# Gate rows from diagonal products instead of from summed partial rows, in a one-layer encoder

### What does this kernel compute?

```python
def reference(x, c, w_mod, b_mod, w_in, ..., w_out, ln1_g, ln1_b, w_up, conv_w, conv_b, w_down, ln2_g, ln2_b):
    c_act = jax.nn.silu(c)                      # c: (1, 2048), x: (1, 256, 2048), all float32
    mod = c_act @ w_mod[l] + b_mod[l]           # w_mod: 2048 x 12288
    sh1, sc1, gt1, sh2, sc2, gt2 = [m[:, None, :] for m in jnp.split(mod, 6, axis=-1)]
    h = x * (1.0 + sc1) + sh1
    proj = h @ w_in[l]
    # four mixers: RWKV-7, sparse attention with an indexer, band attention, retention
    mix = jnp.concatenate([y_a, y_b, y_c, y_d], axis=-1) @ w_out[l]
    x = _layer_norm(DEEPNORM_ALPHA * x + (1.0 + gt1) * mix, ln1_g[l], ln1_b[l])
    h = x * (1.0 + sc2) + sh2
    gate, up = _split(h @ w_up[l], (D_FF, D_FF))
    f = jax.nn.silu(_causal_dwconv(gate, conv_w[l], conv_b[l])) * up
    x = _layer_norm(DEEPNORM_ALPHA * x + (1.0 + gt2) * (f @ w_down[l]), ln2_g[l], ln2_b[l])
    return x
```

### What does the change do?

The gate rows are no longer made from the accumulators. All parts are reduced to columns in `MC`, with the bias in them. VectorE multiplies an identity matrix by a column of `MC`, four 128-column pieces at a time, and TensorE multiplies a matrix of ones by that diagonal tile, which gives the row on all partitions. Parts 4 to 9 are now summed up in their own order, so parts 8 and 9 (`sc2`) are the ones that are reduced late, ahead of the transposes of the first layer norm, and parts 10 and 11 are reduced behind up block 5. The two loads of bias rows and the addition on one partition are gone, and so is the bias of one in the evictions of the gate rows. On TensorE up block 6 and on VectorE up block 5 are written out, outside of the loops.

```diff
@@ buffers
-    GB2, ZT2 = sb("GB2", [P, D], 64), sb("ZT2", [P, 512], 76)
+    GB2, DGM2, ZT2 = sb("GB2", [P, D], 64), sb("DGM2", [P, 4, 512], 168), sb("ZT2", [P, 512], 76)
-    BROW, ZT1 = sb("BROW", [P, 2, MOD_W], 128), sb("ZT1", [P, 512], 136)
+    DGM1, ZT1 = sb("DGM1", [P, 4, 512], 128), sb("ZT1", [P, 512], 136)
@@ GpSimd
-            parts(6, MOD_PARTS - 2, -2)
-            parts(4, 6, 4)
-            b_row = lambda at: b_mod[0:1, at * P:at * P + D].rearrange("a (s n) -> a s n", s=2)
-            pool.wait_ge(at_y, 2)
-            pool.dma_start(BROW[0:1, :, :], b_row(GT1)).then_inc(brow_in, 16)
+            parts(4, MOD_PARTS - 2)
 
             pool.wait_ge(d_done, 1)
             pool.wait_ge(mod_done, MODS_IN)
             pool.memset(ACC2[:, :, :], 0.0).then_inc(zeroed, 1)
-            pool.wait_ge(zeroed, 3)
-            pool.dma_start(ACC2[0:1, :, :], b_row(GT2)).then_inc(brow_in, 16)
@@ ScalarE (GB1, and GB2 in the same way)
-                act.activation(GB1[:, nb * 512:(nb + 1) * 512], M[nb][:, :], ACT.Identity, bias=ONES[:, 0:1]).then_inc(gb_act, 1)
+                act.activation(GB1[:, nb * 512:(nb + 1) * 512], M[nb][:, :], ACT.Copy).then_inc(gb_act, 1)
@@ VectorE
-                at = slice(8 * m + 16, 8 * m + 24)
+                at = slice(8 * m, 8 * m + 8)
...
+            def gate_rows(col, dgm, nbs=range(4)):
+
+                for nb in nbs:
+                    dve.tensor_tensor(dgm[:, nb, :].rearrange("p (a n) -> p a n", a=4),
+                                      IDENT.unsqueeze(1).broadcast_to((P, 4, P)),
+                                      bc(MC[:, col + 4 * nb:col + 4 * nb + 4], (P, 4, P)), ALU.mult)\
+                       .then_inc(gb_dve, 1)
...
+                    if kind == "attention" and 13 <= a < 17:
+                        dve.wait_ge(mod_col, 6)
+                        gate_rows(GT1, DGM1, [a - 13])
...
-                if n == N0_OUT - 2:
-                    dve.wait_ge(brow_in, 16)
-                    dve.wait_ge(mod_done, MODS_IN)
-                    dve.tensor_tensor(ACC[0:1, :, :], ACC[0:1, :, :], BROW[0:1, :, :], ALU.add).then_inc(gb_dve, 1)
...
+            def two_parts(col):
+
+                dve.wait_ge(mod_sum, col // 8 + 2)
+                dve.tensor_tensor(MC[:, col:col + 16], M[3][:, 0:16], BMC[:, col:col + 16], ALU.add)\
+                   .then_inc(mod_col, 2)
...
-            dve.wait_ge(mod_col, 8)
+            two_parts(SC2)
+            dve.wait_ge(mod_col, MOD_PARTS - 2)
...
-            dve.wait_ge(brow_in, 32)
+            dve.wait_ge(zeroed, 3)
             up_block(0, False, len(EARLY))
             with dve.Fori(1, UP_MODS + 1) as i:
                 up_block(i, True)
-            with dve.Fori(UP_MODS + 1, N_UP) as i:
+            own[0], own[1] = n_own + OWN_UP * (UP_MODS + 1), None
+            up_block(UP_MODS + 1, False)
+            own[0], own[1] = n_own + OWN_UP * (UP_MODS + 2), None
+            two_parts(GT2)
+            dve.wait_ge(mod_col, MOD_PARTS)
+            gate_rows(GT2, DGM2)
+            with dve.Fori(UP_MODS + 2, N_UP) as i:
                 up_block(i, False)
@@ TensorE
-            def mod_reduce(m):
+            def mod_reduce(m, acc=ACC, at=0):
 
                 for q in range(8):
-                    ins = mm(M[3][:, q:q + 1], ACC[:, m % 2, q * P:(q + 1) * P], ONES[:, 0:1],
+                    ins = mm(M[3][:, at + q:at + q + 1], acc[:, m % 2, q * P:(q + 1) * P], ONES[:, 0:1],
                              start=True, stop=True)
                 ins.then_inc(mod_sum, 1)
...
-            def gate_rows(acc):
+            def gate_rows(dgm, done, banks):
                 for nb in range(4):
-                    mm(M[nb][:, :], ONES, acc[:, nb // 2, nb % 2 * 512:nb % 2 * 512 + 512], start=True, stop=True)\
-                        .then_inc(gb_pe, 1)
+                    pe.wait_ge(gb_dve, done + nb + 1)
+                    mm(banks[nb][:, :], ONES, dgm[:, nb, :], start=True, stop=True).then_inc(gb_pe, 1)
...
-            pe.wait_ge(gb_dve, 1)
-            gate_rows(ACC)
+            gate_rows(DGM1, 0, M)
             w_out_chunks(0, (6, 7))
             for b in range(1, N_OUT_BLOCKS):
                 w_out_chunks(b, range(CH_IN))
+            pe.wait_ge(mod_done, MODS_IN)
             pe.wait_ge(gb_act, 4)
+            for m in (8, 9):
+                mod_reduce(m, at=8 * (m % 2))
+
+            pe.wait_ge(mod_col, 10)
...
             pe.wait_ge(mod_done, MOD_PARTS * KT)
-            gate_rows(ACC2)
-            with pe.Fori(UP_MODS + 2, N_UP) as i:
+            for m in (MOD_PARTS - 2, MOD_PARTS - 1):
+                mod_reduce(m, ACC2, 8 * (m % 2))
+            up_block(UP_MODS + 2)
+            pe.wait_ge(mod_col, MOD_PARTS)
+            gate_rows(DGM2, 4, M)
+            with pe.Fori(UP_MODS + 3, N_UP) as i:
                 up_block(i)
```

More of the change, by code:

```diff
@@ L277, in encoder_layer @@
         mod_done, mod_sum, mod_col = sem("mod_done"), sem("mod_sum"), sem("mod_col")
-        brow_in = sem("brow_in")
         c_in, cf_in, x_in, prow_in = sem("c_in"), sem("cf_in"), sem("x_in"), sem("prow_in")
@@ L449, in _, with parts @@
                                wm6[:, t, 0:2, m * 512:(m + 1) * 512]).then_inc(mod_in[s], 16)
-            def parts(first, last, turn):
+            def parts(first, last):
                 with pool.Fori(first, last) as m:
                     for t in range(KT):
-                        pool.wait_ge(mod_done, m * KT + (turn * KT + t - RING + 1))
+                        pool.wait_ge(mod_done, m * KT + (t - RING + 1))
                         pool.dma_start(MODR[:, t % RING, :], wm[:, t, ds(m * MOD_W, MOD_W)])\
                             .then_inc(mod_in[t % RING], 16)
-            parts(6, MOD_PARTS - 2, -2)
-            parts(4, 6, 4)
-            b_row = lambda at: b_mod[0:1, at * P:at * P + D].rearrange("a (s n) -> a s n", s=2)
-            pool.wait_ge(at_y, 2)
-            pool.dma_start(BROW[0:1, :, :], b_row(GT1)).then_inc(brow_in, 16)
+            parts(4, MOD_PARTS - 2)
             pool.wait_ge(d_done, 1)
@@ L784, in _ @@
                     for nb in range(4):
-                        act.activation(GB2[:, nb * 512:(nb + 1) * 512], M[nb][:, :], ACT.Identity, bias=ONES[:, 0:1]).then_inc(gb_act, 1)
+                        act.activation(GB2[:, nb * 512:(nb + 1) * 512], M[nb][:, :], ACT.Copy).then_inc(gb_act, 1)
             for t in range(2):
```

### What does the profiler show before the change?

How to read it: one execution, slowest core, us unless ns; L and a number is a source line. 1 busy time by engine, 2 the same in 40 slices (tenths; PEclk the granted TensorE clock), 3 DMA queues, 4 the chain that set the end, 5 groups by cost and what they waited for, 6 DMA issues and landing times.

```text
span 1432.5 us, 23097 instructions
## 1 busy us (share of the span) xinstructions
PE 1331.2 (93%) x8833; PEld 1211.6 (85%) x8833; DVE 975.0 (68%) x1266; ACT 538.7 (38%) x765; POOL 158.4 (11%) x223
## 2 busy tenths in 40 slices
PE   1989879999899999997999999999999999999994
PEld 1878779889797677787999999999999998888883
DVE  5776787787779877658877787556555554545545
ACT  1000533332433434434444343534444453333331
POOL 4332111101011111002710100000000000000001
PEclk9899999999999999998999999999999999999997
DMA  9999875666567665763587877555565647665561
GB/s 358 385 384 374 299 274 166 221 189 199 160 203 265 214 198 207 278 202 105 172 278 254 303 249 256 176 170 183 176 188 164 204 152 228 245 195 191 183 199 59
DMA packets 142879, 318.98 MB, mean 223 GB/s; under 512 B 12142, under 2 KB 19680, under 8 KB 141792
## 3 DMA queue, kind: packets, MB, share of 16 engines
q1 hardware_dynamic: 114528, 213.23, 45.6%
q0 software_dynamic: 28288, 104.89, 21.0%
HBM read 315.98 MB, written 2.10 MB: 222 GB/s over the span
## 4 chain that ended last, share of the span: by engine, by line
PE 74%; DVE 14%; DMA 8%; issue 2%; ACT 1%; POOL 0%; DVEq 0%; SPq 0%; ACTq 0%; POOLq 0%
PE G L1377 65%; PE M L1377 8%; DVE ACC L836 5%; DMA MODA<-in_w_mod_dram 5%; DVE WLO L816 2%; DMA RAW<-in_w_in_dram 2%; DMA RAW<-in_w_out_dram 1%; PE M L1541 0%; ACT WHI L521 0%; DVE SC L1113 0%; DVE X L1361 0%; DVE X L1370 0%; DVE SM L1111 0%; PE M L1645 0%; DVE SM L1125 0%
## 5 line engine op out<-in xcount | busy, mean ns | idle before, releaser
L1377 PE MATMUL G<-HHI,WHI 128*128 128x256 f32 (+1 forms) x1744 | 503.8, 289 | 0.0
L1377 PE MATMUL G<-HLO,WHI 128*128 128x256 f32 (+1 forms) x1744 | 495.8, 284 | 0.0
L1377 PE MATMUL G<-HHI,WLO 128*128 128x256 f32 (+1 forms) x1744 | 495.7, 284 | 0.0
L1377 PEld LDWEIGHTS G<-HHI,WHI 128*128 128x128 f32 (+1 forms) x1744 | 336.4, 193 | 4.3 <-issue 3.7
L1377 PEld LDWEIGHTS G<-HLO,WHI 128*128 128x128 f32 (+1 forms) x1744 | 336.4, 193 | 0.5 <-issue 0.5
L1377 PEld LDWEIGHTS G<-HHI,WLO 128*128 128x128 f32 (+1 forms) x1744 | 335.9, 193 | 0.0
L816 DVE TENSOR_TENSOR WLO<-RAW,WHI 128x1024 fp32r<-128x1024 f32 x182 | 221.2, 1222 | 165.5 <-ACT WHI L521 161.8
L821 DVE TENSOR_TENSOR WLO<-RAW,WHI 128x1024 fp32r<-128x1024 f32 x174 | 217.6, 1270 | 140.1 <-ACT WHI L527 140.0
L521 ACT ACTIVATE WHI<-RAW 128x1024 fp32r<-128x1024 f32 x182 | 192.0, 1059 | 206.3 <-PE G L1377 168.5
L527 ACT ACTIVATE WHI<-RAW 128x1024 fp32r<-128x1024 f32 x174 | 179.9, 1054 | 185.2 <-PE G L1377 151.1
L836 DVE SCALAR_TENSOR_TENSOR ACC<-MODR,SM,ACC 128x1024 f32<-128x1024 f32 x118 | 150.7, 1277 | 17.2 <-DMA MODR<-in_w_mod_dram 14.7
(11 more groups left out here) (276 smaller groups left out, 1385.0 us busy)
## 6 DMA issues: line engine op xcount, KB each, us to landing
RAW<-in_w_up_dram SPq DMA_DIRECT2D x176, 512.0 KB, 4.4
MODR<-in_w_mod_dram POOLq DMA_DIRECT2D x160, 512.0 KB, 5.8
RAW<-in_w_in_dram SPq DMA_DIRECT2D x88, 512.0 KB, 5.9
RAW<-in_w_down_dram SPq DMA_DIRECT2D x88, 512.0 KB, 4.3
MODA<-in_w_mod_dram POOLq DMA_DIRECT2D x32, 512.0 KB, 13.8
RAW<-in_w_out_dram SPq DMA_DIRECT2D x32, 512.0 KB, 4.7
X<-in_x_dram SPq DMA_DIRECT2D x2, 1024.0 KB, 9.3
XR<-in_x_dram POOLq DMA_DIRECT2D x2, 1024.0 KB, 8.5
```

The lines of the kernel that those rows point to most:

```text
L1377: return pe.matmul(out_, l, r, start=start, stop=stop, skip_group_check=True)
```

### How long did it take before?

| what | value |
|---|---|
| time, median of 3 runs | 1434.29 us (1432.62 to 1437.16) |
| time of the profiled execution, and its span | 1434.29 us, 1432.5 us |
| TensorE busy | 1331.2 us, 93% |
| VectorE busy | 975.0 us, 68% |
| ScalarE busy | 538.7 us, 38% |
| GpSimd busy | 158.4 us, 11% |
| chain that ended last, by engine | PE 74%, DVE 14%, DMA 8%, issue 2%, ACT 1% |

### What was predicted before the run?

TensorE was taken to bound attention, the output projection and the up and down blocks; -1.8 + 0.5 + 0.2 + 3.9 = +2.8 us gave 1437.1 us, within 0.3% of before (chance 0.68), range 1433.5 to 1440.5.

### What happened to the run time?

The edit cost 0.52% of the run time.

The kernel after takes 1441.48 us in the median (1436.92 to 1446.07), the kernel before 1434.29 us: the ratio is 1.0052, 95% interval 1.0041 to 1.0063, so it is 7.5 us (5.9 to 9.0) slower. That is beyond the 0.3% and above the end of the range.

What follows compares the result with a forecast made beforehand.

Steps and rivals of the forecast that it cites:

- the work taken out: Ahead of the output projection: no addition on one partition and earlier GpSimd loads save 1.4 to 2.2 us, likely 1.8.
- the price of the late products: Between the up blocks: 16 more reductions, which nothing hides, cost +3.4 to +4.4 us, likely +3.9.
- Attention: In attention: four VectorE products of 128x512, 2.8 us in all, fit unevenly into VectorE's free time and cost +0.5 us.
- Before the transposes: Ahead of the transposes: 16 reductions hidden in 7.02 us of TensorE idle time; small VectorE addition and wait cost +0.2 us.
- The next split after the diagonal products: Behind the late reductions: four diagonal products delay the split about 3.2 us; its product is due later, so +0.
- The strongest other way: Late reductions cost only 2 us and earlier loads remove 2.9 us of output projection stalls: about 1429.5 us; faster had 0.06.

### Why was the prediction wrong?

**The main cause** of the slower kernel is the 16 one-column products that sum parts 10 and 11 over the partitions, 32 instructions between up blocks 5 and 6, where TensorE is busy all the time. With them left out of the kernel after it took 1434.80 us, 1.0010 of before (0.9998 to 1.0022), so they account for 6.0 of the 7.5 us. The rest is, as far as the traces show, the output projection, which starts its long run of products 1.2 us later. In the trace of the kernel after the 16 products cost 6.64 us: 4.59 us themselves, and 2.05 us in the up block behind them.

**Two steps failed.** The forecast was +2.8 us and the measured difference +7.5 us. The larger part of the miss, 3.0 us, is the work taken out: -1.8 us were forecast for it, and the trace has +1.2 us. Some 2.1 us are the price of the late products: 3.9 us were forecast, and leaving them out saved 6.0. Against that stand 0.5 us that were counted too high in attention and ahead of the transposes. Either miss alone would have left the time inside the range, at about 1440.1 or 1439.2 us.

**The first failed step: the price of the late products.** The prediction gave 3.4 to 4.4 us, likely 3.9, from products of the input stage at full clock, and "nothing hides them". At full clock that was right: in the kernel before with these products added they took 3.57 us, and with 128 columns 3.57 us too. What was missing is the clock. In the trace of the kernel after, some 2 us into the products it fell from 2.4 to 1.2 GHz though TensorE showed no idle time, and the dense products behind ran at half of it for 4 us more. That is 6.64 - 3.57 = 3.1 us on top, and with one of the row loads put back the trace has the same (6.67 us). With four times as many products the effect is plain: with one column each they took 24.56 us and the block behind 48.62, with 128 columns each 14.29 and 46.07, and the times were 1461.82 and 1449.14 us.

The Trainium skill's page "TensorE: Matmul & The Clock Gate" (What's actually happening) says that the gate is set by how busy the PE has been recently. In this case being busy in the records did not keep the clock up: of two runs of products, both 100% busy, the one of one-column products fell to 0.50 and the one of 128-column products stayed at 1.00. The same page notes that the monitor's window runs freely and does not start anew with the kernel; by that, the same products would meet the fall in some executions and not in others. The traces agree as far as they go: single sets of 16 lost the clock in two (the kernel after, and the kernel after with one row load put back) and kept it in one (added to the kernel before).

**The second failed step: the work taken out, whose sign was wrong.** The prediction counted -1.4 to -2.2 us for the addition on one partition, and for large loads that start sooner. The low part did come 1.3 us earlier, but the output projection ended no earlier: with the addition alone removed from the kernel before the time was 1.0006 of before (0.9995 to 1.0016), as TensorE only waits longer for the weight chunks: its long run of products starts 50.09 us after the subtraction of the mean from `YD` on VectorE, against 50.18 us. And the sooner start of the GpSimd loads (two of 1 MB of `x`, two of 1 MB of layer-norm rows, four of 0.5 MB of modulation rows: 6 MB) did harm. Measured from the same instruction in ten traces, the long run starts after 49.85 to 50.18 us with a small row load ahead of the large ones, and after 51.42 to 52.07 us without it; putting that load back into the kernel after gave 49.85 us. The delay lies in the load of one weight chunk, issued at the same place in all ten: it takes 19.23 to 19.46 us with the row load and 20.79 to 21.41 us without. So in place of -1.8 us stand +1.2 us in the trace of the kernel after. The page "DMA: Bandwidth & Descriptors" (Issuing engines are not separate DMA queues) says that transfers of all issuing engines end up on the same 16 DMA engines and interleave. The traces agree: the DMA engines are 0.93 to 0.94 busy from 562 to 590 us, and the weight chunk lands later when GpSimd's large loads are issued sooner. The large loads are issued 2.59 us after the start of the memset before (556.95 to 559.54 us) and 1.75 us after it (557.12 to 558.87 us) without the row load; how these 0.8 us become 1.2 us or more, and whether any other small delay in place of the row load would do the same, is not shown by a run.

**Attention: right in kind, too high.** The prediction expected +0.5 us for four diagonal products on VectorE. They took 0.68 us each, and TensorE came out of the stretch at 532.52 us against 532.36 us before; it had come in 0.09 us later, so the products cost less than 0.1 us.

**Before the transposes: right.** The 16 early reductions took 3.97 us in idle time of 7.02 us, and the stretch grew by 0.1 us (from 14.37 to 14.46 us, from the last product of the output projection to the first up block), where 0.2 was expected.

**The next split after the diagonal products: right.** In the kernel after without the late products, block 6 stood beside all four diagonal products on VectorE and took 46.1 us, as the others. In the kernel after the split itself came at 948.69 us, some 2.8 us late once the 3.0 us by which the whole place had moved are taken off; 3.2 us were expected.

**The sum of the trace.** +0.16 (up to the end of attention) +1.24 (output projection, loads) +1.55 (see below) +0.09 (layer norm) +6.64 (late products) = 9.7 us, against a difference of the spans of 9.7 us. The 1.55 us are a fall of the clock behind a wait for weight chunks: the 252 matmul instructions of the long run took 59.02 us instead of 57.47, with the clock at 0.50 from 592 to 594 us, after TensorE had stood idle until 591.37 us. It is seen in three traces, among them the kernel before with the products added, whose output projection is unchanged, and not in the other seven. So it is not an effect of the change, as far as ten traces can tell, and without it the sum is 8.1 us, inside the 5.9 to 9.0 us that the times give.

**The strongest other way** was that the products cost 2 us and the earlier loads removed the stalls, 1429.5 us. That sum does not come out: 1437.1 us less 1.9 and less 2.9 is 1432.3 us; 1429.5 is reached only by taking both from the time of before, without the other terms. Neither happened: the products cost at least 3.57 us, and the stalls of the stretch from 562 to 590 us grew from 2.9 to 3.3 us.

**What stays open** is how often a single set of 16 products loses the clock, and so how much of the 6.0 us is the clock. A trace shows one execution, but each execution has its mean granted clock on record. That was 0.9698 over 20 executions of the kernel after and 0.9721 over 12 without the late products; 0.0023 of some 1,440 us is 3.3 us (an estimate), as if the clock fell nearly every time. The other forms do not bear this out. With one row load put back it was 0.9715 (12 executions) and with the products added to the kernel before 0.9724 (8), against 0.9715 and 0.9722 (26 and 17) for the kernel before. Spread over block 6 it was 0.9700 (6), though the trace of that form has the full clock there (and a fall in the output projection). So the 3.1 us are shown in two traces and not as the usual cost. The times do not part them either: the forms that kept the clock in their traces (spread over block 6, and 128 columns) took 1440.43 and 1440.02 us, only 1.0 and 1.5 us below the kernel after, and their intervals overlap with its own. What the 16 products cost by the times was 3.6 us in the kernel before, 5.2 us in the kernel after with one row load put back (both against the kernel before), and 6.0 us by leaving them out.

### What carries over to other kernels?

Price a small product that is put between dense ones at two clocks: if a run of them brings the granted clock down, it costs its own time, the half clock, and part of the block behind it, which no row of the kernel before shows. Where the operand allows it, try such products with more columns: 16 of them cost the same 3.57 us at full clock with 1 or 128 columns, and of 64 in a row only the narrow ones lost the clock, 12.7 us in the time; for 16 the times show no gain that is clear of the noise. Removing work ahead of a stretch that waited for its loads gained nothing here, and taking out a small load of 8 KB cost 1.2 us or more, so look first at what moves forward behind it.

### What was unexpected in the hardware?

- A TensorE that the records show busy without a gap was granted half its clock: from about 943.5 to 950.3 us in the kernel after, and from about 941 to 968 us with 64 one-column products. The same number of products with 128 columns kept 1.00.
- A product of one column took as long as one of 128: 3.57 us for 32 instructions of either width, 0.11 us each.
- An issue of 6 MB of large loads 0.8 us sooner, counted from the memset ahead of them, went with a delay of 1.2 us or more in the products fed by another queue: one weight chunk of 512 KB took 20.79 to 21.41 us to land instead of 19.23 to 19.46.
